# Column sums of the modulation products folded through DRAM, and the residual rows of the feed-forward layers moved to the down product

**Profile.** One profiled execution on the slowest core, in us unless ns is written; L12 is line 12 of the kernel. 1 busy time (PEld: TensorE's weight loads), 2 busy tenths in 40 slices (PEclk: granted clock), 3 DMA queues, 4 the chain that ended last, 5 costly groups with the idle time before them and its releaser, 6 DMA issues.

```text
span 3166.0 us, 46111 instructions
## 1 busy us (share of the span) xinstructions
PE 3006.9 (95%) x19763; PEld 2441.4 (77%) x19788; DVE 1982.2 (63%) x3051; ACT 1091.1 (34%) x1667; POOL 97.6 (3%) x116
## 2 busy tenths in 40 slices
PE   6999999999988999998999999999999998899999
PEld 5877788887866888884877778778887777778887
DVE  5856897787468896787455677654444255554353
ACT  2334432233146432233333333342224344542122
POOL 0000000000000000000002222000000001000000
PEclk8999999999999999998999999999999999999999
DMA  7751554545530454542210000233322220032232
GB/s 230 192 160 54 181 179 163 183 160 173 189 105 21 157 196 146 200 163 65 95 49 11 13 13 10 103 89 104 93 93 95 83 91 27 8 107 93 94 106 80
DMA packets 236545, 346.09 MB, mean 109 GB/s; under 512 B 19621, under 2 KB 121965, under 8 KB 236341
## 3 DMA queue, kind: packets, MB, share of 16 engines
q1 hardware_dynamic: 221236, 329.63, 32.3%
q10 hardware_dynamic: 15104, 13.52, 1.4%
HBM read 340.97 MB, written 2.15 MB: 108 GB/s over the span
## 4 chain that ended last, share of the span: by engine, by line
PE 80%; DVE 11%; ACT 4%; DMA 3%; issue 1%; SPq 0%; DVEq 0%; ACTq 0%
PE bank L141 79%; DVE w_tiles L150 2%; PE bank L144 1%; DVE w_low L150 1%; DMA first_ada<-in_w_ada 1%; ACT w_high L147 1%; DMA weight_ring<-in_d_w_in 1%; DVE ada_acc L162 1%; DVE w_g L150 1%; ACT w_tiles L147 1%; DVE x_natural L162 1%; ACT stage L147 1%; ACT L147 0%; DVE x_sm L168 0%; DVE x_natural L150 0%
## 5 line engine op out<-in xcount | busy, mean ns | idle before, releaser
L150 DVE TENSOR_TENSOR w_low<-weight_ring,w_high 128x2048 fp32r<-128x2048 f32 (+2 forms) x212 | 463.7, 2187 | 455.0 <-ACT w_high L147 454.8
L147 ACT ACTIVATE w_high<-weight_ring 128x2048 fp32r<-128x2048 f32 (+2 forms) x212 | 388.1, 1831 | 610.4 <-DMA weight_ring<-in_mlp_down 179.2
L141 PE MATMUL bank<-u_high,w_high 128*128 128x512 f32 x1472 | 577.3, 392 | 12.0 <-DVE w_low L150 6.2
L141 PE MATMUL bank<-u_high,w_low 128*128 128x512 f32 x1472 | 573.8, 390 | 0.0
L141 PE MATMUL bank<-u_low,w_high 128*128 128x512 f32 x1472 | 573.8, 390 | 0.0
L141 PE MATMUL bank<-w_high,u_high 128*128 128x512 f32 x896 | 353.1, 394 | 7.2 <-DVE w_low L150 2.5
L141 PE MATMUL bank<-w_low,u_high 128*128 128x512 f32 x896 | 350.9, 392 | 0.0
L141 PE MATMUL bank<-w_high,u_low 128*128 128x512 f32 x896 | 350.6, 391 | 0.0
L141 PEld LDWEIGHTS bank<-u_high,w_high 128*128 128x128 f32 x1472 | 276.9, 188 | 70.3 <-ACT stage L147 7.0
L141 PEld LDWEIGHTS bank<-u_high,w_low 128*128 128x128 f32 x1472 | 276.9, 188 | 58.3
L141 PEld LDWEIGHTS bank<-u_low,w_high 128*128 128x128 f32 x1472 | 277.0, 188 | 56.7
(11 more groups left out here) (411 smaller groups left out, 4398.9 us busy)
## 6 DMA issues: line engine op xcount, KB each, us to landing
ada_ring<-in_mod_w SPq DMA_DIRECT2D x48, 1024.0 KB, 7.6
weight_ring<-in_f_w_up SPq DMA_DIRECT2D x44, 1024.0 KB, 5.1
ada_ring<-in_w_ada SPq DMA_DIRECT2D x40, 1024.0 KB, 7.3
weight_ring<-in_mlp_up SPq DMA_DIRECT2D x32, 1024.0 KB, 5.5
weight_ring<-in_mlp_down SPq DMA_DIRECT2D x32, 1024.0 KB, 5.0
weight_ring<-in_f_w_down SPq DMA_DIRECT2D x24, 768.0 KB, 4.6
weight_ring<-in_m_w_in SPq DMA_DIRECT2D x16, 1024.0 KB, 10.4
weight_ring<-in_d_w_in SPq DMA_DIRECT2D x12, 1024.0 KB, 5.2
```

What stands on the lines that cost most here:

```text
L141: return self.e.matmul(out, l, r, start=start, stop=stop, skip_group_check=True)
L147: return self.e.activation(out, in_, f, **kw) if self.live else QUIET
L150: return self.e.tensor_tensor(out, a, b, op) if self.live else QUIET
```

**Starting point.**

| what | value |
|---|---|
| time, median of 3 runs | 3153.66 us (3151.05 to 3163.89) |
| profiled execution: its own time, its span | 3167.36 us, 3166.0 us |
| mean granted TensorE clock of the profiled execution | 0.982 |
| TensorE products busy | 3006.9 us, 95% of the span |
| TensorE weight loads busy | 2441.4 us, 77% |
| VectorE busy | 1982.2 us, 63% |
| ScalarE busy | 1091.1 us, 34% |
| GpSimd busy | 97.6 us, 3% |
| HBM read, written | 340.97 MB, 2.15 MB |
| chain that ended last | TensorE 80%, VectorE 11%, ScalarE 4%, DMA 3% of the span |

**Reference program.**

```python
def first_block(x, c, w_ada, b_ada, ...):
    cs = jax.nn.silu(c)
    for i in range(DEPTH):
        ada = cs @ w_ada[i] + b_ada[i]
        sh1, sc1, g1, sh2, sc2, g2 = [t[:, None, :] for t in jnp.split(ada, 6, axis=-1)]
        u = x * (1.0 + sc1) + sh1
        ...
        x = _layer_norm(DEEPNORM_ALPHA * x + (1.0 + g1) * y, ln_g[i, 0], ln_b[i, 0])
        u = x * (1.0 + sc2) + sh2
        y = _conv_ffn(u, f_w_up[i], f_conv_w[i], f_conv_b[i], f_w_down[i])
        x = _layer_norm(DEEPNORM_ALPHA * x + (1.0 + g2) * y, ln_g[i, 1], ln_b[i, 1])
    return x
...
    for i in range(DEPTH):
        mod = (c_act @ mod_w[i] + mod_b[i])[:, None, :]
        sh1, sc1, gt1, sh2, sc2, gt2 = jnp.split(mod, N_MOD, axis=-1)
        if i == N_A:
            kvm = (c_act @ kv_mod_w + kv_mod_b)[:, None, :]
        ...
```

**Modification.** The sum over the partitions is made in another way. When `ada_acc` is full, it is stored in DRAM (`fold_rows`, two places of 256 KB). It is loaded again as 128 partitions with four parts of 128 columns each, so that partition p holds, in part q, the quarter p % 4 of row 32 q + p // 4. VectorE adds the four parts in two additions (`dve_sum`). TensorE then needs one product with four columns, against the constant `pick`, whose column g is one where p % 4 = g. All of this happens one turn after the sum: a turn folds the block before its own, and the last block is folded in `r_r`. The block that lay in `r_out` moves forward to `d_out`, and the following ones with it. The loaded parts are put in places of SBUF that are free at the time.

The gates of the first feed-forward layer are now stored and loaded after its first up product, and not during the mLSTM output product and ahead of the feed-forward. The rows of the residual (`dve_ln_rows`) are made in the first turn of the first down product.

```diff
@@ -299,7 +300,7 @@
         self.mod = take("modulation_columns", [P, 208])
         self.cs = take("silu_c", [P, 16])
         self.small = take("small", [P, 96])
-        self.fold, self.eps = self.small[:, 64:80], self.small[:, 80:82]
+        self.fold, self.eps, self.pick = self.small[:, 64:80], self.small[:, 80:82], self.small[:, 88:92]
         self.X = take("x_natural", [P, TT, D])
         self.aring = take("ada_ring", [P, 2, 2048])
...
@@ -471,13 +474,13 @@
         d = a["d_w_in"][0]
         lin += [Linear("d_qk", "f", d, 4, pair(0), ada=blocks("m0", 5, 4)),
                 Linear("d_v", "t", d, 2, wide(2 * D), ada=blocks("m0", 9, 2)),
-                Linear("d_out", "t", a["d_w_out"][0], 2, wide(0), ada=blocks("m0", 11, 1))]
-        lin += [Linear("f1_up0", "f", up[1], 6, halves(0), ada=blocks("m1", 0, 6)),
+                Linear("d_out", "t", a["d_w_out"][0], 2, wide(0), ada=blocks("m0", 11, 1) + blocks("m1", 0, 1))]
+        lin += [Linear("f1_up0", "f", up[1], 6, halves(0), ada=blocks("m1", 1, 6)),
                 Linear("f1_dn0", "t", down[1], 2, wide(0), 12, 0, ada=blocks("kv", 0, 2)),
-                Linear("f1_up1", "f", up[1], 5, halves(6), ada=blocks("m1", 6, 5)),
+                Linear("f1_up1", "f", up[1], 5, halves(6), ada=blocks("m1", 7, 5)),
                 Linear("f1_dn1", "t", down[1], 2, wide(0), 10, 12 * P, ada=blocks("kv", 2, 2))]
         lin += [Linear(f"r_{n}", "t", a[f"rw_w{n}_2"][0], 2, wide(0)) for n in "rkv"]
-        lin += [Linear("r_out", "t", a["rw_wo_2"][0], 2, wide(0), ada=blocks("m1", 11, 1))]
+        lin += [Linear("r_out", "t", a["rw_wo_2"][0], 2, wide(0))]
...
@@ -489,13 +492,16 @@
                 Linear("x_out", "t", a["fx_wo_2"][0], 2, wide(0))]
         lin += mlp(1)
         at = turn = 0
-        self.ada_bank = {}
+        self.takes, summed = {}, None
         for x in lin:
             x.first, x.turn0 = at, turn
             at += x.turns * len(x.pieces)
             turn += x.turns
-            for i, b in enumerate(x.ada or ()):
-                self.ada_bank[b] = x.group(i)
+            for i, b in enumerate(x.ada):
+                if summed is not None:
+                    self.takes[x.name, i] = summed
+                summed = b
+        self.takes["r_r", 0] = summed
         self.lin = {x.name: x for x in lin}
         self.weights = [tile for x in lin for tile in x.tiles()]
...
@@ -566,6 +574,7 @@
         sp.dma_start(self.r_a1[:], cut("rw_a1_2")).then_inc(*self.lora_in.landed("r in"))
         for w in range(first.first + 2, first.first + 4):
             self.sp_weight(sp, w)
+            self.sp_sum_in(sp)
         sp.wait_ge(self.T, "turned", "r", KT - 1)
         sp.dma_start(self.kk_row, self.row("rw_kk_2").partition_broadcast(P)).then_inc(*self.wkv_const_in.landed())
...
@@ -627,6 +636,8 @@
             for w in range(L.first + i * per, L.first + i * per + early):
                 if w >= AHEAD:
                     self.sp_weight(sp, w)
+                if name != "d_out" or w > L.first + i * per:
+                    self.sp_sum_in(sp)
             if i < len(L.ada):
                 self.sp_ada(sp, L.ada[i])
             for w in range(L.first + i * per + early, L.first + (i + 1) * per):
@@ -637,9 +648,51 @@
         for s in range(2):
             if b > len(self.ada_first):
                 sp.wait_ge(self.V, "ada used", b - 1, s)
+                if s:
+                    self.sp_sum_out(sp, b - 1)
             src = w[s * 512:(s + 1) * 512, :].rearrange("(k p) n -> p k n", p=P)
             dst = self.aring[:, s, :].rearrange("p (k n) -> p k n", k=4)
             sp.dma_start(dst, src).then_inc(*self.ada_in[s].landed(b))
+
+    def sp_sum_out(self, sp, b):
+        sp.wait_ge(self.V, "ada summed", b)
+        if b - 2 >= len(self.ada_first):
+            sp.wait_ge(self.fold_in, b - 2)
+        sp.dma_start(self.fold_rows[b % 2], self.aacc[:]).then_inc(*self.fold_out.landed(b))
+        self.stored_sum = b
+
+    def sp_sum_in(self, sp):
+        b = self.stored_sum
+        if b > self.loaded_sum:
+            tile, passed = self.sum_place(b)
+            sp.wait_ge(self.fold_out, b)
+            if passed:
+                sp.wait_ge(*passed)
+            if b > len(self.ada_first):
+                sp.wait_ge(self.T, "ada", b - 1)
+            src = self.fold_rows[b % 2].rearrange("a n -> (a n)").rearrange("(q p m) -> p q m", q=4, p=P)
+            sp.dma_start(tile.rearrange("p (q m) -> p q m", q=4), src).then_inc(*self.fold_in.landed(b))
+            self.loaded_sum = b
+
+    def sum_place(self, b):
+        name, i = next(k for k, x in self.takes.items() if x == b)
+        last = lambda name: (self.T, "used", self.lin[name].tile(self.lin[name].turns - 1, len(self.lin[name].pieces) - 1))
+        if name in ("m_qk", "m_v") or (name, i) == ("m_o", 0):
+            return self.m_o[:, 3, 512:D], (self.V, "first summed", 3)
+        if name in ("d_qk", "d_v"):
+            return self.d_o[:, 3, 512:D], last("f0_dn1")
+        if name == "r_r":
+            return self.r_k[:, 3, 512:D], last("f1_dn1")
+        return self.sum_top[:], (self.T, "gate sums", "m") if name[0] == "m" else (self.T, "used", self.lin["d_out"].tile(0, 0)) if name == "d_out" else None
+
+    def dve_sum(self, v, name, i):
+        if (name, i) in self.takes:
+            b = self.takes[name, i]
+            parts = self.sum_place(b)[0].rearrange("p (q m) -> p q m", q=4)
+            v.wait_ge(self.fold_in, b)
+            v.tensor_tensor(parts[:, 0:2, :], parts[:, 0:2, :], parts[:, 2:4, :], ALU.add).then_inc(*self.V.up())
+            v.wait_ge(self.V)
+            v.tensor_tensor(parts[:, 0, :], parts[:, 0, :], parts[:, 1, :], ALU.add).then_inc(*self.V.up("folded", b))
 
 
...
@@ -724,8 +777,7 @@
                         m.then_inc(*self.T.up("sum", name, i, b))
                         self.free[bank] = (ends(b), "got", name, i, b)
                 self.T.mark("used", w)
-            if i < len(L.ada):
-                self.pe_ada(pe, L.ada[i])
+            self.pe_ada(pe, name, i)
 
     def pe_linear_t(self, pe, name, x, ends, u=None, hidden=None, between=None, beside=None):
...
@@ -754,26 +806,25 @@
                 if not final:
                     m.then_inc(*self.T.up())
                 self.T.mark("used", w)
-            if i < len(L.ada):
-                self.pe_ada(pe, L.ada[i])
+            self.pe_ada(pe, name, i)
             if between and i == 0:
                 between()
 
-    def pe_ada(self, pe, b):
-        bank = self.ada_bank.get(b, 7)
-        pe.wait_ge(self.V, "ada summed", b)
-        if bank in self.free:
-            pe.wait_ge(*self.free[bank])
-        for j in range(4):
-            m = pe.matmul(self.bank[bank][:, j:j + 1], self.aacc[:, j * P:(j + 1) * P], self.ones[:, 0:1], True, True)
-        m.then_inc(*self.T.up("ada", b))
-        self.free[bank] = (self.V, "mod", b)
-
-    def dve_ada_take(self, v, b):
-        _, bias, at, _ = self.ada_blocks[b]
-        v.wait_ge(self.T, "ada", b)
-        v.tensor_tensor(self.mod[:, at:at + 4], self.bank[self.ada_bank.get(b, 7)][:, 0:4], bias, ALU.add).then_inc(
-            *self.V.up("mod", b))
+    def pe_ada(self, pe, name, i):
+        if (name, i) in self.takes:
+            b, bank = self.takes[name, i], self.lin[name].group(i)
+            pe.wait_ge(self.V, "folded", b)
+            if bank in self.free:
+                pe.wait_ge(*self.free[bank])
+            pe.matmul(self.bank[bank][:, 0:4], self.sum_place(b)[0][:, 0:P], self.pick, True, True).then_inc(*self.T.up("ada", b))
+            self.free[bank] = (self.V, "mod", b)
+
+    def dve_ada_take(self, v, name, i):
+        if (name, i) in self.takes:
+            b, bank = self.takes[name, i], self.lin[name].group(i)
+            _, bias, at, _ = self.ada_blocks[b]
+            v.wait_ge(self.T, "ada", b)
+            v.tensor_tensor(self.mod[:, at:at + 4], self.bank[bank][:, 0:4], bias, ALU.add).then_inc(*self.V.up("mod", b))
 
     def dve_ada(self, v, b):
         cs = self.ada_blocks[b][3]
@@ -782,13 +833,12 @@
             for t in range(4):
                 col = cs[:, 4 * s + t:4 * s + t + 1]
                 src = self.aring[:, s, t * 512:(t + 1) * 512]
+                v.wait_ge(self.V)
                 if s == t == 0:
-                    v.wait_ge(self.V)
                     if b > len(self.ada_first):
-                        v.wait_ge(self.T, "ada", b - 1)
+                        v.wait_ge(self.fold_out, b - 1)
                     v.tensor_scalar(self.aacc[:], src, col, None, ALU.mult).then_inc(*self.V.up())
                 else:
-                    v.wait_ge(self.V)
                     v.scalar_tensor_tensor(self.aacc[:], src, col, self.aacc[:], ALU.mult, ALU.add).then_inc(*self.V.up())
             self.V.mark("ada used", b, s)
...
@@ -858,15 +908,19 @@
         a.dma_start(tiles[0][:], self.row("ln_g")[n * D:(n + 1) * D].partition_broadcast(P)).then_inc(*self.ln_in[n].landed())
```

(59 more changed lines are left out.)

**Predicted.** The prediction took TensorE to bound the kernel where the change acts, VectorE close behind; 33 + 6 + 3 us saved less about 15 given back made 27 us net, so 3127 us, range 3108 to 3147 us.

**Outcome.** The kernel now needs 1.0% more time.

The changed kernel takes 3189.86 us (median of 4 runs, 3184.89 to 3194.46); the kernel before takes 3152.49 us beside it (3151.05 to 3163.89). The ratio is 1.010, with a 95% interval of 1.008 to 1.0119: slower by 1%, some 32 us by the ratio and 37 us by the two medians, where 0.8% faster was forecast. The profiled execution of after took 3184.89 us. That of before took 3167.36 us, 15 us above its own median. The two traces are therefore only 18 us apart, and stages are compared rather than ends.

What follows compares the result with a forecast made beforehand.

Steps and rivals of the forecast that it cites:

- 15 us given back: Whole kernel: about 15 us of the savings lost again, including 5 to 12 us allowed for waits in the plain turns.
- The saving of passes: TensorE, each of 48 blocks: two of eight passes left, saving 0.65 to 0.7 us a block, 31 to 33 us.
- In the plain turns TensorE's fold now waits behind VectorE's last split; I allow 5 to 12 us.: Values and output gate turns: TensorE's fold waits behind VectorE's last split of the turn, costing 5 to 12 us.
- The waits for the same turn's sum: TensorE's waits for the sum of the same turn, 6.9 us, may go since the previous block is folded; 6 counted.
- The rows were to leave the up turns: Up turns: some 5 us of VectorE per feed-forward leaves, where TensorE lost a few us waiting for weights; 3 saved.
- behind two tiles of ready work: First feed-forward: gates come through DRAM just before its down product, behind two tiles of ready work; no cost in the sum.
- The store and load of each block: Each block's fold: one store and one load are added, off the path.
- The strongest way to the other side: Fold late in most turns, TensorE waits 1 us or more in each of 48, near 3172 us; over 0.5% slower: 0.08.
- slack eaten: Two short VectorE additions per block, about 0.7 us with gaps, 34 us in all, eat VectorE's slack in the up turns.

**Why the prediction was wrong.**

The prediction was 3127 us, 0.8% faster, the sum of 33 us of passes, 6 us of waits and 3 us by the rows saved and 15 us given back; measured was 1.0% slower. **The main cause is the place of the two additions in VectorE's queue.** In five turns of the plain products (both turns of the mLSTM values, the first of its output gate, of the attention values, and of the RWKV r) they stand behind VectorE's last weight split, which itself stands behind ScalarE's split and ScalarE's last eviction of the turn. TensorE comes to its small product at the turn's end and waits for this chain, 5.47 us in four of the five and 7.59 us in the fifth, 29.5 us in all, where it waited 6.9 us in two of these turns before; the granted clock falls behind the waits. Moving the additions ahead of that split, and nothing else, took the kernel from 1.010 times the time of the kernel before to 1.0006 times (0.9988 to 1.0023), that is 30 us. Putting five waits for the same splits into the kernel before, and nothing else, made it slower by 0.94% (0.67 to 1.21%), again 30 us.

**The saving of passes** (six of eight short passes of TensorE for each block) was forecast at 0.65 to 0.7 us a block. Right: five turns of each second up product took 110.0 us instead of 113.6 us, 0.72 us a turn, in every trace that had the fold. Multiplying this by 48 was wrong. In the turns where VectorE or a layer norm ends last, TensorE waits for those in any case. In the kernel with the additions ahead of the split and the rows back in the up product, the stages that became shorter gave 23 us (3.2 us in the mLSTM queries, 7.2 us in the second up products, 2.8 us in the second down products, 4.7 us up to and with the attention output product, 5 us in the rest), not 33; this leaves out the RWKV recurrence, which has no such pass.

**"In the plain turns TensorE's fold now waits behind VectorE's last split; I allow 5 to 12 us."** This is the step that failed. The mechanism was named, and its size was not read from the rows: 30 us instead of 5 to 12. The stages of the mLSTM values and output gate alone grew by 9.5 and 8.3 us, those of the attention values and RWKV r by 2.5 and 9.0 us: 29 us. Two things were missed. The chain behind the end of a turn is serial (0.6 us eviction, 1.9 us and 2.3 us for the two halves of the split, 0.8 us for the additions), and the first three links stand in the trace of before with their lengths. And such waits cost more than they last: the five waits put alone into the kernel before added 17 us of waiting (24.1 us for 6.9 us) and 30 us of time. In the changed kernel the granted clock was 0.92 instead of 1.00 over the mLSTM values and 0.89 instead of 0.93 over their output gate.

**The waits for the same turn's sum, 6.9 us, were to go.** They did not. They stood in the first turn of the output gate (2.77 us) and of the attention values (4.13 us), and even with the additions moved ahead of the last split TensorE waited there, 4.12 and 5.62 us. Folding the block before frees TensorE from waiting for the data, but the additions stood in VectorE's queue behind the same turn's eight operations on the sum (6 us). No kernel here has the additions ahead of those.

**The rows were to leave the up turns at a gain of some 3 us.** Against the kernel before, the first up products became shorter by only 0.1 and 2.2 us, passes included, although six turns with fewer passes alone would give 4.3 us: the fold's additions took most of the room that the rows left (VectorE was busy for 130.5 us of the stage in layer 0, for 133.1 us before), and the clock over that stage was 0.96 instead of 1.00. With both in the up product of layer 0, VectorE was busy for 139.9 of 153.5 us and the stage took 8.4 us more than before; moving the rows out took that back. But nothing was charged for them in the down product, where ten microseconds of VectorE's work stand between a late split and the first eviction, and TensorE waited 4.5 and 5.3 us for the bank. With the rows alone put back, the whole did not move (1.0092 times the time of before, against 1.010). The rows are not the cause of the loss, and no gain either.

**The gates were to come "behind two tiles of ready work", at no cost.** Wrong, and not in the sum at all. The term was put at nothing without a reason. From the end of the up product to the split behind the gates the chain took 20.9 us (10.78 us of it the store and 5.90 us the load, one after the other), and two tiles of this stage are some 17 us of products, at 67.2 us for its eight before; VectorE sat 12 us idle for the load in the changed kernel. With the gates stored ahead of the turning of the up product's input and loaded right behind it, and the rows in the up product both times, the first down product fell from 73.0 to 65.8 us.

**The store and load of each block were held to be off the path.** Right as far as the traces show: 25 MB more moved, and the turns in which nothing else changed (the second up and down products) became shorter by just what the passes take. No wait of TensorE is put down to such a load. The strongest way to the other side that the prediction named, a fold that arrives late in most turns, did not happen: the loss came out of VectorE's order in five.

**VectorE's additions were charged as slack eaten.** They took 32 us more of VectorE. In the second up products they cost nothing; in the first, together with the rows, TensorE waited 4.1 us for them in layer 0. They stood in the sum only as slack eaten; what they cost came from where they stood.

So the balance of the change, with the additions ahead of the last split, the gates early and the rows in the up product, is 0.2% (0.9979 times the time of before, 0.9965 to 0.9994), 7 us of the 33 us that TensorE was to be spared. What takes the rest is the first up product or the first down product, 5 to 8 us a layer by where the rows are, and the turns in which TensorE was not what ended last, the two with waits of 4 to 5 us among them. In layer 0 the granted clock falls for a while behind the layer norm before the first up product in all kernels with the fold, and in neither without it (0.94 to 0.96 in that stage, against 1.00); in layer 1 it is not so clear (0.95 to 1.00 with the fold). Why is open. TensorE waits 2.6 us there for the first rows, where it made the eight passes before, but no run took that apart.

**What to carry to other kernels.**

When work of one engine is handed to another, the place of the new instruction in the second engine's queue decides, more than its length: two additions of 0.8 us together, whose data were ready, cost 30 us over five turns because they stood behind a split that waits for the end of the turn. They were late in two of the five even ahead of that split, behind 6 us of other work. Write down the whole serial chain from the end of a turn to what the critical engine needs next, link by link from the rows, and put short work that it needs ahead of anything that waits or is long. A saving per turn, read in one turn, counts only in the turns where that engine ends last. A round trip through DRAM that has slack where it stands has none after it was moved by one stage.

**What the runs showed of the hardware.**

In these traces a wait of TensorE of 4 us or more cost its own length and then a stretch at the lower of its two clock levels, 1.2 GHz instead of 2.4 GHz. In the first down product with late gates TensorE waited once, 4.4 us, and the granted clock over the 73.0 us was 0.95; with the gates early there was no wait, the clock was 1.00, and the stage took 65.8 us. The wait and 5% of 73 us make 8 us. In the kernel before with the five waits the eight passes right behind a wait took 1.87 us; elsewhere in the trace before they took 0.94 us. The Trainium skill, in TensorE: Matmul & The Clock Gate, section Terms, puts the penalty of throttled time at that time times the missing share of the clock; the trace agrees within 1 us, since the wait and that penalty add up to about 8 us (4.4 us and 0.05 times 73.0 us) for the 7.2 us measured.

The store of the gates, 1024 values that go out as single elements of 4 bytes, took 10.78 us to land in one trace and 10.99 us in another. The load of 512 KB right behind it took 5.90 us in the first and 11.86 us in the second. The stores of the sums, 256 KB in rows of 2 KB, took 6.1 us in the median.

The RWKV v product and the recurrence, which no kernel here changes, were 4 to 8 us shorter in all six traces with the fold (405.3 to 408.2 us) than in the two without it (412.9 and 412.6 us). Nearly all of it is the clock: over this whole part its mean was 0.98 in both traces without the fold and 0.99 to 1.00 in the six with it, and 2% of 413 us is 8 us. The windows of 80 us that start 81.2 us behind the first eviction of k, in the kernel before and in the kernel with the additions ahead of the split and the rows in the up product:

```profile
1645.00:1725.00 80.00, 76.01 (x1239) 54.72 (x1243) 39.61 (x77) 28.65 (x55) 15.38 (x20) 0.96 0.04 10
```

```profile
1643.70:1723.70 80.00, 76.00 (x1313) 56.40 (x1317) 42.09 (x83) 31.11 (x61) 16.33 (x22) 1.00 0.04 10
```

In this window the clock is 0.96 in both traces without the fold and 1.00 in all six with it. What holds it up there is open: no run took it apart, and with two traces on one side it may be chance.
